# First weights of two stages requested one stage earlier, in buffers that outlive the stage

**Profiler page.** One profiled execution on the slowest core, in us unless ns is written; L12 is line 12 of the kernel. 1 busy time (PEld: TensorE's weight loads), 2 busy tenths in 40 slices (PEclk: granted clock), 3 DMA queues, 4 the chain that ended last, 5 costly groups with the idle time before them and its releaser, 6 DMA issues. The chain is left out here.

```text
span 3506.3 us, 42753 instructions
## 1 busy us (share of the span) xinstructions
PE 3188.4 (91%) x14997; PEld 1735.8 (50%) x14998; DVE 1244.8 (36%) x3059; ACT 882.5 (25%) x1714; POOL 581.8 (17%) x1035
## 2 busy tenths in 40 slices
PE   8988988969796999999889999999989969988886
PEld 6665673448543433433356666666644434333332
DVE  5665554457244212222333332222222241122224
ACT  1022223414212111111134444444420011111111
POOL 0000001046111112211221111111110001121213
PEclk9888999979798999999999999999989979999998
DMA  7730001123216989997621111100031168899975
GB/s 294 258 132 4 0 0 37 49 61 78 90 66 271 371 340 383 416 401 290 252 79 37 36 37 36 37 9 28 1 128 36 36 250 327 331 426 424 409 310 224
DMA packets 181626, 612.93 MB, mean 175 GB/s; under 512 B 54637, under 2 KB 105544, under 8 KB 148462
## 3 DMA queue, kind: packets, MB, share of 16 engines
q1 hardware_dynamic: 150414, 566.45, 41.8%
q0 software_dynamic: 22080, 42.01, 3.1%
q10 hardware_dynamic: 8992, 2.62, 0.3%
HBM read 592.59 MB, written 52.99 MB: 184 GB/s over the span
## 5 line engine op out<-in xcount | busy, mean ns | idle before, releaser
L1901 PE MATMUL ret_pqkv<-ret_w,hT_mix 128*128 128x512 f32 x1024 | 452.4, 595 | 1.9 <-PEq L2641 1.9
L2474 PE MATMUL f0e_pgu<-f0w_gu,f0e_xT 128*64 128x512 f32 x1568 | 344.6, 595 | 8.3 <-issue 4.5
L1763 PE MATMUL mo_py<-mo_w,mixT 128*128 128x512 f32 x768 | 335.3, 597 | 5.7 <-DMA mo_w<-in_hy_w_out_dram 3.2
L2474 PE MATMUL f1e_pgu<-f1w_gu,f1e_xT 128*64 128x512 f32 x1344 | 296.9, 596 | 8.7 <-issue 5.0
L1901 PEld LDWEIGHTS ret_pqkv<-ret_w,hT_mix 128*128 128x128 f32 x1024 | 190.5, 191 | 218.0 <-issue 218.0
L1763 PEld LDWEIGHTS mo_py<-mo_w,mixT 128*128 128x128 f32 x768 | 146.0, 192 | 187.8 <-issue 178.9
L2474 PEld LDWEIGHTS f0e_pgu<-f0w_gu,f0e_xT 128*64 128x64 f32 x1568 | 124.1, 138 | 223.4 <-issue 223.4
L1909 PE MATMUL ret_pgate<-ret_w,hT_mix 128*128 128x256 f32 x1024 | 231.6, 379 | 0.0
L2493 PE MATMUL f1e_pd<-f1w_d,f1e_hidT 128*64 128x512 f32 x672 | 168.3, 653 | 43.6 <-DMA f1w_d<-in_moe_w_down_dram 41.8
L2474 PEld LDWEIGHTS f1e_pgu<-f1w_gu,f1e_xT 128*64 128x64 f32 x1344 | 106.6, 138 | 194.0 <-issue 189.2
L1909 PEld LDWEIGHTS ret_pgate<-ret_w,hT_mix 128*128 128x128 f32 x1024 | 189.6, 190 | 23.6 <-issue 0.5
(11 more groups left out here) (559 smaller groups left out, 4688.5 us busy)
## 6 DMA issues: line engine op xcount, KB each, us to landing
f0w_gu<-in_moe_w_gate_dram SPq DMA_DIRECT2D x32, 2048.0 KB, 11.1
f0w_gu<-in_moe_w_up_dram SPq DMA_DIRECT2D x32, 2048.0 KB, 17.4
f0w_d<-in_moe_w_down_dram SPq DMA_DIRECT2D x64, 1024.0 KB
f1w_gu<-in_moe_w_gate_dram SPq DMA_DIRECT2D x32, 2048.0 KB
f1w_gu<-in_moe_w_up_dram SPq DMA_DIRECT2D x32, 2048.0 KB
f1w_d<-in_moe_w_down_dram SPq DMA_DIRECT2D x64, 1024.0 KB
mixT<-in_ada_w_dram SPq DMA_DIRECT2D x80, 512.0 KB, 5.5
ret_w<-in_ret_w_in_dram SPq DMA_DIRECT2D x16, 1024.0 KB, 9.9
```

What stands on the lines that cost most here:

```text
L1763: mm = pe.matmul(py[t % 3][:, half * 512:(half + 1) * 512], mixT[:, kk, t * P:(t + 1) * P], ws[:, kk, half * 512:(half + 1) * 512], start= ...
L1901: mm = pe.matmul(p_qkv[s % 2][:, :], g.hT[:, kk, t * P:(t + 1) * P], w[h % 2][:, kk, 0:512], start=(kk == 0), stop=(kk == KD - 1))
L2474: mm = pe.matmul(pgu[s][half * HALF:(half + 1) * HALF, :], xT[u % 2][:, kk, s * HALF:(s + 1) * HALF], ew.gu[u][:, :, kk, half * FH:(half + ...
```

**Old kernel.**

| | us |
|---|---|
| median of 3 runs (lowest, highest) | 3499.45 (3497.33, 3504.12) |
| the profiled execution: its own time | 3508.01 |
| its span in the profile | 3506.3 |
| TensorE matmuls busy | 3188.4 (91%) |
| VectorE busy | 1244.8 (36%) |
| PE waits at L663 for the DMA of hi_wa | 9.3, once |
| PE waits at L684 for VectorE's hi_lat | 7.3, once |
| PE waits at L460 for the DMA of gc_w | 9.6 |

**Task.**

```python
mod = c_act @ ada_w[layer] + ada_b[layer]          # 6 vectors of 1024
h = x * (1.0 + sc_m) + sh_m
proj = h @ w_in                                    # 1024 x (416 + 1536 + 16 + 512)
h_mla, h_gdn = jnp.split(proj, [MLA_COLS], axis=-1)
y_mla = latent_attention(h_mla, positions, q_norm, w_uq, kv_norm, w_ukv)
# inside gated_deltanet: qkv goes through a causal depthwise convolution of 4 taps and silu,
# q and k are normalized; a, b give the decay and beta; gate is silu'd; then the chunked delta rule
y_gdn = gated_deltanet(h_gdn, conv_w, a_log, dt_bias, o_norm)
y = jnp.concatenate([y_mla, y_gdn], axis=-1) @ w_out
x = layer_norm(DEEPNORM_ALPHA * x + (1.0 + gt_m) * y, ln_mix_g[layer], ln_mix_b[layer])
```

**Patch.** Two small classes hold the weights and their semaphores, in buffers on the right side of the local memory. `HybridWeights` is made before `constants`, and its three loads are asked for at the end of SyncE's stream there, behind the loads of ada_w and x. `ConvolveWeights` is made after `hybrid_inputs`, and the loads of blocks 0 and 1 of gc_w are asked for in `attention`. The blocks from 2 on are asked for in `gdn_convolve` as before. The buffers are freed after the stage that reads them. Arithmetic and the order of matmuls stay.

```diff
-def constants(g, x):
+def constants(g, x, hw):
...
             for t in range(NT):
                 sp.dma_start(g.xin[:, t, :], x[t * P:(t + 1) * P, :]).then_inc(g.x_in, 16)
+            hw.loads(sp, io)
...
+class ConvolveWeights:
+    def __init__(self, g, ctx):
+        self.w = [ctx.enter_context(g.nc.sbuf_tensor(f"gc_w{u}", [P, KD, P], F32, side="right")) for u in range(2)]
+        self.w_in = g.sems(ctx, "gc", "w_in0", "w_in1")
+        self.cols = g.io["hy_w_in"][0].rearrange("(k p) n -> p k n", p=P)[:, :, MLA_COLS:MLA_COLS + QKV]
+
+    def load(self, sp, m):
+        sp.dma_start(self.w[m % 2][:, :, :], self.cols[:, :, m * P:(m + 1) * P]).then_inc(self.w_in[m % 2], 16)
...
-            for m in range(CT):
-                if m >= 2:
-                    sp.wait_ge(proj, m - 1)
-                sp.dma_start(w[m % 2][:, :, :], w_dram[:, :, MLA_COLS + m * P:MLA_COLS + (m + 1) * P])\
-                    .then_inc(w_in[m % 2], 16)
+            for m in range(2, CT):
+                sp.wait_ge(proj, m - 1)
+                cw.load(sp, m)
...
+class HybridWeights:
+    def __init__(self, g, ctx):
+        self.NA = MLA_COLS + 2 * HEADS
+        right = lambda name, n: ctx.enter_context(g.nc.sbuf_tensor("hi_" + name, [P, KD, n], F32, side="right"))
+        self.wa, self.wg = right("wa", self.NA), right("wg", HEADS * GD)
+        self.w_in, self.gate_w_in = g.sems(ctx, "hi", "w_in", "gate_w_in")
+
+    def loads(self, sp, io):
...
+        sp.dma_start(self.wa[:, :, 0:MLA_COLS], w_dram[:, :, 0:MLA_COLS]).then_inc(self.w_in, 16)
+        sp.dma_start(self.wa[:, :, MLA_COLS:self.NA], w_dram[:, :, ab0:gate0]).then_inc(self.w_in, 16)
+        sp.dma_start(self.wg[:, :, :], w_dram[:, :, gate0:HY_IN]).then_inc(self.gate_w_in, 16)
...
         @block.sync
         def _(sp):
-            sp.dma_start(wa[:, :, 0:MLA_COLS], w_dram[:, :, 0:MLA_COLS]).then_inc(w_in, 16)
-            sp.dma_start(wa[:, :, MLA_COLS:NA], w_dram[:, :, ab0:gate0]).then_inc(w_in, 16)
-            sp.dma_start(wg[:, :, :], w_dram[:, :, gate0:HY_IN]).then_inc(gate_w_in, 16)
...
@@ attention, sync
             sp.dma_start(wk_all[:, :, :], io["mla_w_ukv"][0].rearrange("p (h n) -> p h n", h=HEADS)[:, :, 0:NOPE])\
                 .then_inc(w_in, 16)
+            for m in range(2):
+                cw.load(sp, m)
...
@@ build
+        hybrid_w = ExitStack()
+        hw = HybridWeights(g, hybrid_w)
...
-                hybrid_inputs(g, o)
-                attention(g, o)
+                hybrid_inputs(g, o, hw)
+                hybrid_w.close()
+                convolve_w = ExitStack()
+                cw = ConvolveWeights(g, convolve_w)
+                attention(g, o, cw)
...
-                gdn_convolve(g, o, d)
+                gdn_convolve(g, o, d, cw)
+                convolve_w.close()
```

More of the change, by code:

```diff
@@ L374, in __init__, with gdn_convolve @@
         self.low_dram = [g.nc.dram_tensor(f"gd_low{u}", [64, 256], F32).ap() for u in range(2)]
-def gdn_convolve(g, o, d):
+class ConvolveWeights:
[5 more added lines that the diff above has]
+        sp.dma_start(self.w[m % 2][:, :, :], self.cols[:, :, m * P:(m + 1) * P]).then_inc(self.w_in[m % 2], 16)
+def gdn_convolve(g, o, d, cw):
     nc, io = g.nc, g.io
-    w_dram = io["hy_w_in"][0].rearrange("(k p) n -> p k n", p=P)
     H = HEADS
@@ L382, in gdn_convolve @@
     with ExitStack() as ctx:
-        w = [g.sb(ctx, f"gc_w{u}", [P, KD, P]) for u in range(2)]
+        w, w_in = cw.w, cw.w_in
         acc = [g.sb(ctx, f"gc_acc{u}", [P, T]) for u in range(2)]
@@ L403, in gdn_convolve @@
         silud = g.sems(ctx, "gc", "silud0", "silud1")
-        w_in = g.sems(ctx, "gc", "w_in0", "w_in1")
         block = g.stage(ctx)
@@ L572, in _, with hybrid_inputs @@
                     roots(m - 1)
-def hybrid_inputs(g, o):
+class HybridWeights:
[5 more added lines that the diff above has]
+    def loads(self, sp, io):
+        w_dram = io["hy_w_in"][0].rearrange("(k p) n -> p k n", p=P)
+        ab0 = MLA_COLS + QKV
+        gate0 = ab0 + 2 * HEADS
+        sp.dma_start(self.wa[:, :, 0:MLA_COLS], w_dram[:, :, 0:MLA_COLS]).then_inc(self.w_in, 16)
+        sp.dma_start(self.wa[:, :, MLA_COLS:self.NA], w_dram[:, :, ab0:gate0]).then_inc(self.w_in, 16)
+        sp.dma_start(self.wg[:, :, :], w_dram[:, :, gate0:HY_IN]).then_inc(self.gate_w_in, 16)
+def hybrid_inputs(g, o, hw):
     nc, io = g.nc, g.io
-    w_dram = io["hy_w_in"][0].rearrange("(k p) n -> p k n", p=P)
-    ab0 = MLA_COLS + QKV
-    gate0 = ab0 + 2 * HEADS
     NA = MLA_COLS + 2 * HEADS
@@ L587, in hybrid_inputs @@
     with ExitStack() as ctx:
-        wa = g.sb(ctx, "hi_wa", [P, KD, NA])
-        wg = g.sb(ctx, "hi_wg", [P, KD, GW])
+        wa, wg, w_in, gate_w_in = hw.wa, hw.wg, hw.w_in, hw.gate_w_in
         wq = g.sb(ctx, "hi_wq", [P, 2, HEADS * QD])
@@ L605, in hybrid_inputs @@
         pq = [g.ps(ctx, f"hi_pq{i}", [P, 1024]) for i in range(2)]
-        (w_in, gate_w_in, w2_in, proj, gated, copied, squared, msd, rsd, lnd, scaled, roped, latTd, latTok, krTd, krTok, vd, vok,
+        (w2_in, proj, gated, copied, squared, msd, rsd, lnd, scaled, roped, latTd, latTok, krTd, krTok, vd, vok,
          qd, qrope, added, weighed, modded) = g.sems(
-            ctx, "hi", "w_in", "gate_w_in", "w2_in", "proj", "gated", "copied", "squared", "msd", "rsd", "lnd", "scaled", "roped",
+            ctx, "hi", "w2_in", "proj", "gated", "copied", "squared", "msd", "rsd", "lnd", "scaled", "roped",
             "latTd", "latTok", "krTd", "krTok", "vd", "vok", "qd", "qrope", "added", "weighed", "modded")
@@ L807, in _, with attention @@
                     ch.do(dve.tensor_copy(dst[:, :, 0:NOPE], src[:, :, 0:NOPE]))
-def attention(g, o):
+def attention(g, o, cw):
     nc, io = g.nc, g.io
@@ L2789, in build @@
         turned_rows(g, mix0, "mix0")
+        hybrid_w = ExitStack()
+        hw = HybridWeights(g, hybrid_w)
         g.xin = xctx.enter_context(nc.sbuf_tensor("m0_xin", [P, NT, D], F32, side="right"))
         g.x_in, = g.sems(xctx, "m0", "x_all")
-        constants(g, x)
+        constants(g, x, hw)
         with ExitStack() as mixer:
```

**Effect.** About level: a run takes 0.39% less time than it did.

| | before | after |
|---|---|---|
| median of 7 runs each, side by side, us | 3501.81 | 3488.41 |
| lowest, highest | 3495.12, 3504.37 | 3483.19, 3490.75 |
| ratio, 95% interval | | 0.9961 (0.9950 to 0.9971) |
| span of the profiled execution | 3506.3 | 3484.1 |

The ratio makes 3501.81 x 0.0039 = 13.7 us, with an interval of 10.2 to 17.5. The two spans differ by 22.2 us; these are single executions, and the one of before lies above its median. Times are therefore taken from the medians, and the traces are read piece by piece. In these rows one float32 matmul of the code counts as two.

The account below looks back on a forecast made before the run. Weight loads alone were taken to hold TensorE, on the path, at the projection and convolution openings. Gains of 9.3 + 6.5 = 15.8 us from 3499.45 gave 3483.7, expected 3484 us, range 3476 to 3491.

Parts of the forecast that it names:

- The projection gains 9.3 us: 7.4 of wait and 1.9 of clock: Projection opening: removing the weight wait saves 7.4 us, and avoiding the slow start about 1.9, together 9.3 us.
- The clock holds over a gap of 2 us: Projection and convolution openings: with a gap of only 2 us, TensorE's clock is expected to hold in both places.
- The added 3.7 MB find idle engines and land before 50 us: Stage before the projection: early loads of 3.7 MB meet DMA share 0.01 in 36 to 44 us, landing before 50.
- The convolution gains only 6.5 us: Convolution opening: TensorE needs gc_la; vectors landing 1 us sooner start the second block near 546.9 instead of 553.41, 6.5 us.
- Nothing is given back after that: After the second block's start at the convolution: the sum has no loss term; later stages are taken as unchanged.
- The way to the other side: First stage pushed back up to 9.5 us, convolution saving lost to gc_la and lower clocks: about 3503 us; slower, chance 0.03.

Follow-up runs that it names:

- two variants that open this stage the same way: Against the kernel before: only the projection's weights early, 3493.84 us; both weight sets and the convolution's three small vectors early, 3482.28 us.
- the first variant: Only the projection's weights asked for early, the convolution's in their own stage, against the kernel before: 3493.84 us, ratio 0.9979.

**Why the prediction was right in its direction and size, and where it was off.**

The main cause of the measured gain is the end of two waits for weights, one at the opening of the projection and one at the opening of the convolution, both on TensorE's path. With only the projection's weights asked for early the kernel took 3493.8 us (7.4 us less than the kernel before, by the ratio to its 3501.1), with only the first two of the convolution's twelve weight blocks early 3491.9 us (9.1 us less); with both, 13.7 us less (interval 10.2 to 17.5). The forecast was 15.8 us less, a time of 3484 us; measured was 3488.4. Of the 4.4 us between these times, 2.4 are the base: the forecast subtracted from 3499.45 us, the median of three runs, and seven gave 3501.81.

- **The projection gains 9.3 us: 7.4 of wait and 1.9 of clock.** The sum was about 1 us too high. Three traces with these weights early put the transposes of the latents, near the end of this stage, at 225.2 to 226.6 us, three without them at 233.4 to 235.1 us: 8.4 us between the means. The wait was worth 7.1 us (first matmul at a mean of 52.2 instead of 59.3 us, leaving out the run in which TensorE did matmuls of no use during the wait). The stage in front opens 0.4 to 0.5 us later, as SyncE is still issuing the added loads until 38.5 us, and takes a little back.
- **The clock holds over a gap of 2 us.** This step failed in part. The granted clock before the projection was 1.00 in every trace. After a gap of 2.0 to 2.1 us it stayed at 1.00 in the profiled execution of the changed kernel (16 matmuls in 6.04 us), but fell to 0.57 and 0.61 of full speed, near the lower level of 1.2 GHz, in two variants that open this stage the same way (16 matmuls in 7.73 us). So of the 1.9 us that the forecast counted in full, two of three traces gave 0.3 us in these matmuls. Nor did the difference last: from the first matmul of the stage to the latents' transposes the changed kernel took 174.0 us and the two variants 173.2 and 173.4, because the clock falls and rises several times later in the stage, at a different moment in each trace (from 70 to 110 us it averaged 0.83 in the changed kernel and 0.87 in the first variant). Even two traces of kernels with the same instructions in this stage and the same late weights took 175.9 and 173.8 us there. At the convolution the clock held in all three traces in which the first block's matmuls start with the stage (32 in 13.97 us). The Trainium skill's page "TensorE: Matmul & The Clock Gate", section "What's actually happening", says that one kernel can show different numbers of slow matmuls from run to run. These traces agree: 6.04 and 7.73 us for the same instructions after gaps of 2.13 and 2.00 to 2.04 us.
- **The added 3.7 MB find idle engines and land before 50 us.** Right. They moved at 354 GB/s from 36 to 44 us, where 5 GB/s moved before, and nothing moved any more from 49 us on. TensorE did not wait for either weight tile at the opening, and the first stage's last VectorE work on the modulation vectors, which hangs on the loads of ada_w, started at 37.93 us, before at 37.95.
- **The convolution gains only 6.5 us, since TensorE must then wait for the decay logarithms, whose chain starts when small vectors land.** The mechanism was right, and the sharpest part of the forecast: the new wait was 1.90 us, and the matmuls of the second weight block started 18.3 instead of 25.5 us after ScalarE's last copy of the attention stage, 7.2 us sooner. The forecast had 6.5, since it guessed that the vectors would land 1 us sooner; they landed 1.7 us sooner. With the small vectors asked for early too the wait disappeared, the stage became another 3.8 us shorter, and the kernel took 3482.3 us (18.9 us less than before, interval 13.3 to 24.5).
- **Nothing is given back after that.** A term was missing from the sum; the forecast named lower clocks after the new wait only in its case for a slower kernel. In the changed kernel's trace the clock was 0.77 in the first 6.6 us of the second block, right behind the new wait, and the stage ended with 5.9 us of gain, 1.4 less than that block had at its start. In the variant with the convolution's weights alone the wait was as long (2.02 us), the clock stayed at 1.00, and the gain was 7.4 us. That the forecast's 6.5 lies between them is partly luck: a landing guessed 0.7 us too late stood against a missing 1.4 us.
- **The way to the other side, a first stage held up by up to 9.5 us by the added loads, with the time saved at the convolution lost again.** It did not come: the first stage was held up by 0.5 us, by the issuing and not by the transfers, and of 7.2 us saved at the convolution 1.4 were lost.

The forecast's terms sum to 2.1 us more than the measured difference. In the changed kernel's own trace the two places gave 8.6 and 5.9 us, 14.5 together, where the forecast had 9.3 and 6.5. The interval of the measured difference is wider than these gaps, so the times neither prove nor refute this split.

**What to carry to other kernels.**

A load at the head of a stage that opens with TensorE costs its whole latency (7.4 us here from the stage's opening), and it is nearly free to move into the stage in front when that stage leaves the DMA engines idle and there is room for the buffer (0.5 us here). The gains of the two stalls added within what the times can tell. When the first load is moved, look for what the same opening needs next: here three small vectors then bound it, and moving them too was worth another 3.8 us in the trace. Count the clock that a stall costs apart from the stall, and as a range: a remaining gap of 2 us lowered the clock in some executions and not in others.

**What the runs showed that was not expected.**

- The same short gap of TensorE did not always do the same to its clock, and what tells the cases apart stays open. After 1.8 us at the convolution's opening it stayed at 1.00 in four of four traces; after 1.9 to 2.1 us, at the projection's opening and before the second weight block, it stayed in three and fell in three (to 0.57, 0.61 and 0.77 of full speed over the next 4 to 7 us). What TensorE had done before was alike: at the projection it was busy for 1.0 to 1.2 of the last 3 us in all four cases. The clock also falls where TensorE has no gap: in the changed kernel it was 0.50 from 100.6 to 103.1 us, in the middle of a run of one-column products that kept TensorE busy without a pause.
- A request on SyncE took much longer behind many others: the request for a 64 KB part of the projection's weights, behind those for 12 MB of ada_w and x, held SyncE for 9.99 us, against 0.58 us when it was asked for at the head of its own stage. It moved the end of the stage by about 0.5 us.
- Most of VectorE's small operations became four to six times slower beside GpSimd. In the decay chain (128 x 64 elements each) the first scalar operation took 0.26 us before GpSimd's gate products began and 1.15 us beside them, the two after it 0.23 and 0.19 against 1.22 and 1.16. The reciprocal took 0.55 us either way. The Trainium skill's "GPSIMD Engine Reference", section "1. Specifications", has GpSimd's interfaces to the local memory (SBUF) shared with VectorE, with contention for operations in a 2-port mode or with two SBUF inputs; the slowing in these traces agrees with that, though which of the two holds for each operation was not tried.
